# A hybrid decoder step: own products unsplit in float32 on four 32-column strips

## What was changed

The weights and the activations of the own products are no longer split. The stationary side is 32 tokens (three groups: 64 prompt tokens in two, the 8 sampled ones, with the 4 rows that the convolution needs, in a third, padded), the moving side 256 weight columns in float32, and four such matmuls write to four strips of 32 PSUM partitions each. One step now covers two pieces of weights (1024 output columns), so an own product is one unit where it was two. The full products keep the split, with a ring of 2 pairs. `w_raw` has 12 buffers, and rooms that fall empty (the split pairs, the split window, the mixer's tiles and others) take pieces later on, 30 places in all. The rows of own results lie on 128 partitions in place of 72. SCHEDULE and LATER are new.

```diff
-RAW = 7
-RING = 5
-LEAD = 4
+RAW = 12
+RING = 2
+LEAD = 3
+LANE = 32
+POS = P // LANE
+GROUPS = 3
...
+CHUNK = D // POS
...
-            def own_product(out, x, w, start, stop):
-
-                pe.matmul(out, x[0], w[0], start=start, stop=False)
-                pe.matmul(out, x[1], w[0], start=False, stop=False)
-                return pe.matmul(out, x[0], w[1], start=False, stop=stop)
...
+                for part in step.parts:
+                    for column in columns_of(what, n):
+                        p = PIECE_AT[what, column, part]
+                        if FIRST_USE[p] == s:
+                            wait_piece(pe, p)
+                    for c in range(PAIR):
+                        k = part * PAIR + c
+                        for g in step.groups:
...
+                            out = lanes_of(u, i)[:, g % 2, :]
+                            for at in range(POS):
+                                mm = pe.matmul(out[at * LANE:(at + 1) * LANE, :], own_t[:, k, g * LANE:(g + 1) * LANE], columns(what, n, part, c, at),
+                                               start=k == 0 and g != 1, stop=k == last_k, skip_group_check=True)
+                mm.then_inc(sem("step_done"), 1)
...
             for p in range(NP):
-                if p >= RAW:
-                    sp.wait_ge(sem("lo_made"), p - RAW + 1)
-                sp.dma_start(w_raw[:, p % RAW], weights[p]).then_inc(sem(f"raw_in{p % RAW}"), 16)
...
+                wait_home(sp, p)
+                sp.dma_start(weight(p), weights[p]).then_inc(sem(f"home_in{home_of[p][0]}"), 16)
...
+        homes = [(w_raw[:, i], None, 0) for i in range(RAW)]
+        for r in range(RING):
+            opens = max(FIRST_USE[p] for p in FULL_PIECES[r::RING])
+            homes += [(w_after[:, i * RING + r], ring_done(r), opens) for i in range(2)]
+        homes += [(w_in_x[:, i], full_done, LAST_FULL) for i in range(x_room)]
...
-            def y_lo(g):
-                here = slice(g * PG, (g + 1) * PG)
-                dve.wait_ge(sem("y_hi_made"), g + 1)
-                dve.tensor_tensor(y_hl[:, here, 1, :], y[:, here, :], f32(y_hl[:, here, 0, :]), ALU.subtract).then_inc(sem("y_split"), 1)
...
-                if p + LEAD < NP:
-                    make_lo(p + LEAD)
...
+                for f in SPLITS[s]:
+                    make_lo(f)
```

More of the change, by code:

```diff
@@ L168 @@
[L168 to L186, removed]
+v 0 0: k_norm 1, v_drain 0
+q 0 2: v_turn 0, v_drain 1
+v 1 0:
+q 0 3: v_turn 1, q_drain
@@ L190 @@
 pb 0 6:
[L191 to L200, removed]
-out 0 1:
[L202 to L207, removed]
+pb 0 7: pb_drain, m_turn 0, m_turn 1, m_turn 2
+out 0 0:
+out 0 1:
+out 0 2: out_drain
+out 0 3: h2_turn 0, h2_turn 1, h2_turn 2, x1_root
 ffn 0 0:
-ffn 1 0: h2_turn 1, x1_root
 ffn 0 1:
 ffn 0 2:
+ffn 0 3:
+ffn 1 0: ffn_drain 0
 ffn 1 1:
-ffn 0 3: ffn_drain 0
 ffn 1 2:
[L215 to L219, removed]
+ffn 1 3:
+ffn 2 0: ffn_drain 1
+ffn 2 1: f_turn 0, ffn_drain 2, f_turn 1
+ffn 2 2:
+ffn 2 3: ffn_drain 3
 ffn 3 0:
-ffn 3 1: f_turn 2
+ffn 3 1:
+ffn 3 2:
+ffn 3 3:
 ffn 4 0:
[L223 to L228, removed]
-ffn 5 1:
[L230 to L253, removed]
+ffn 4 1: ffn_drain 4
+ffn 4 2:
+ffn 4 3:
+ffn 5 0: f_turn 2
+ffn 5 1:
+ffn 5 2: f_turn 3, f_turn 4
+ffn 5 3:
+down 0 0: ffn_drain 5
+down 0 1: f_turn 5
 down 0 2:
-down 0 3: f_turn 10
+down 0 3:
 down 0 4:
@@ L260, with __init__, columns_of @@
 down 0 8:
[L261 to L273, removed]
-"""
+down 0 9:
+down 0 10: down_drain
+"""
+class Step:
+    def __init__(self, what, n, parts, groups):
+        self.what, self.n, self.parts, self.groups = what, n, parts, groups
+def columns_of(what, n):
+    if what == "C" or what in FULL:
+        return [n]
+    return [c for c in (2 * n, 2 * n + 1) if what != "ffn" or c < KF // 2]
 def read_schedule():
-    pieces, plan = [], []
+    steps, plan, pieces = [], [], []
     for line in SCHEDULE.strip().split("\n"):
@@ L282, in read_schedule @@
             head, line = line.split(":")
-            what, n, part = head.split()
-            pieces.append((what, int(n), int(part)))
+            what, n, parts, *groups = head.split()
+            first, last = parts.split("-") if "-" in parts else (parts, parts)
+            step = Step(what, int(n), range(int(first), int(last) + 1), [int(g) for g in (groups[0] if groups else "012")])
+            steps.append(step)
             plan.append([])
+            for part in step.parts:
+                pieces += [(what, c, part) for c in columns_of(what, step.n) if (what, c, part) not in pieces]
         for stage in line.split(","):
@@ L288, in read_schedule @@
                 plan[-1].append(tuple(int(word) if word.isdigit() else word for word in stage.split()))
[L289 to L302, removed]
-NP = len(PIECES)
-UNITS = weight_units(PIECES)
-UNIT_OF = {(what, n): u for u, (what, n, _) in enumerate(UNITS)}
+    return steps, plan, pieces
@@ new lines, with steps_of, pieces_of @@
+STEPS, PLAN, PIECES = read_schedule()
+NP = len(PIECES)
+PIECE_AT = {piece: p for p, piece in enumerate(PIECES)}
+UNITS = list(dict.fromkeys((step.what, step.n) for step in STEPS))
+UNIT_OF = {unit: u for u, unit in enumerate(UNITS)}
+def steps_of(unit, groups=range(GROUPS)):
+    return [s for s, step in enumerate(STEPS) if (step.what, step.n) == unit and any(g in step.groups for g in groups)]
+def pieces_of(step):
+    return [PIECE_AT[step.what, c, part] for part in step.parts for c in columns_of(step.what, step.n)]
@@ new lines, with split_step @@
+FIRST_USE, LAST_USE = {}, {}
+for s, step in enumerate(STEPS):
+    for p in pieces_of(step):
+        FIRST_USE.setdefault(p, s)
+        LAST_USE[p] = s
+FULL_PIECES = [p for p, (what, _, _) in enumerate(PIECES) if what in FULL]
+LAST_FULL = FIRST_USE[FULL_PIECES[-1]]
+def split_step(f):
+    here = FIRST_USE[FULL_PIECES[f]]
+    before = FIRST_USE[FULL_PIECES[f - RING]] if f >= RING else 0
+    return max(here - LEAD, before)
+SPLITS = [[f for f in range(1, len(FULL_PIECES)) if split_step(f) == s] for s in range(len(STEPS))]
@@ L344, in spare_uses @@
         "c_turn": lambda: [("c_t",)],
-        "z_turn": lambda: [("z_t", a[0])],
+        "z_turn": lambda: [("z_t", a[0], i) for i in range(2)],
         "m_turn": lambda: [("m_t", a[0])],
@@ L369, in spare_uses @@
         "y_norm": lambda: [("y_ss", a[0])],
+        "x1_root": lambda: [("x1_ss",)],
         "h2_turn": lambda: [("h2_t", a[0])],
@@ new lines, in wait_step, with wait_unit, wait_bank_read, lanes_of @@
+        def wait_step(eng, s):
+            eng.wait_ge(sem("step_done"), s + 1)
+        def wait_unit(eng, u, groups=range(GROUPS)):
+            wait_step(eng, steps_of(UNITS[u], groups)[-1])
+        def wait_bank_read(eng, u, i):
+            b, n = unit_banks[u][i]
+            eng.wait_ge(unit_read[b], n + 1)
+        def wait_unit_read(eng, u):
+            for i in range(2):
+                wait_bank_read(eng, u, i)
+        def lanes_of(u, i):
+            n = P if UNITS[u] in HALF_UNITS else CHUNK
+            return bank(u, i)[:, 0:(2 - i) * n].rearrange("p (g c) -> p g c", g=2 - i)
@@ new lines, in groups_of, with wait_attended, mixed, convolved @@
+        def groups_of(i):
+            return slice(0, 2) if i == 0 else slice(2, 3)
+        def wait_attended(eng):
+            for j in range(2):
+                wait_read(eng, ("s_pv", j))
+            for t in range(KD):
+                wait_read(eng, ("pv", t))
+        def mixed(eng):
+            eng.wait_ge(sem("y_begun"), NG)
+            wait_full(eng, ("new_state", NG - 1, 1))
+            wait_read(eng, ("x_t", NG - 1, MY_BLOCK))
+        def convolved(eng):
+            eng.wait_ge(sem("conv_done"), len(conv_order))
@@ new lines, in weight, with wait_piece, wait_home @@
+        def weight(p):
+            return homes[home_of[p][0]][0]
+        def wait_piece(eng, p):
+            h, n = home_of[p]
+            eng.wait_ge(sem(f"home_in{h}"), 16 * (n + 1))
+        def wait_home(eng, p):
+            h, n = home_of[p]
+            if n:
+                before = home_holds[h][n - 1]
+                if PIECES[before][0] in FULL:
+                    eng.wait_ge(sem("lo_made"), FULL_PIECES.index(before) + 1)
+                else:
+                    wait_step(eng, LAST_USE[before])
+            elif homes[h][1]:
+                homes[h][1](eng)
@@ L579, in per_head, with z_turned, z_part, stages @@
             return ap.unsqueeze(2).to_broadcast([rows, HG, HD])
-        def stages(p, engine):
-            return PLANS[engine][p]
+        def z_turned(key, i):
+            if i == 0:
+                return spare(key)[:, :].rearrange("p (g j t) -> p g j t", g=2, j=KD)
+            return spare(key)[:, 0:2 * P].rearrange("p (j t) -> p j t", j=KD)[:, :, 0:NS]
+        def z_part(n, i):
+            here = z_t[:, n * KD:(n + 1) * KD, :]
+            return here[:, :, 0:OWN].rearrange("p j (g t) -> p g j t", g=2) if i == 0 else here[:, :, OWN:MINE]
```

(133 more changed lines are left out.)

654 lines of the change are left out of this document (329 added, 325 removed), and 9 rows, old and new, of the table LATER.

## The computation

```python
def hybrid_layer(x, k_past, v_past, conv_state, ssm_state, p):
    h = rmsnorm(x, p['norm1_w'])
    proj = h @ p['w_in']
    q, k, v, z, xbc, dt, ga, gb = jnp.split(proj, _split_points(IN_SIZES), axis=-1)
    ...
    attn = stick_breaking_attention(q, k_all, v_all, sb_bias, past).reshape(b, T, ATTN_WIDTH)
    xbc, conv_new = causal_conv(xbc, conv_state, p['conv_w'], p['conv_b'])
    ...
    y, ssm_new = ssd_chunked(xs, dt, A, Bm, Cm, ssm_state)
    ...
    y = y.reshape(b, T, D_INNER) * jax.nn.silu(z)
    y = rmsnorm(...)
    merged = jax.nn.sigmoid(ga) * (attn @ p['w_pa']) + jax.nn.sigmoid(gb) * (y @ p['w_pb'])
    x = x + merged @ p['w_out']
    h2 = rmsnorm(x, p['norm2_w'])
    x = x + (jax.nn.silu(h2 @ p['w_gate']) * (h2 @ p['w_up'])) @ p['w_down']
```

## Where the time went without the edit

| | |
|---|---|
| time, median of 3 runs | 520.78 us (520.76 to 522.29) |
| span of the profiled execution, slowest core | 518.7 us (all cores 504.7 to 518.7) |
| TensorE (PE) busy | 475.2 us, 92% |
| VectorE (DVE) busy | 381.7 us, 74% |
| ScalarE (ACT) busy | 285.7 us, 55% |
| moved by the queue of the weights | 89.47 MB, 52.9% of 16 engines |
| chain that ended last | PE 49%, DVE 16%, DMA 8%, issue 6%, ACT 6% |
| PE busy, stretches 0-50, 50-350, 350-518 us | 34.96, 286.91, 153.35 us |
| DMA share, same stretches | 0.85, 0.27 to 0.41, 0.83 to 0.98 |
| first `pa` work to the end (the second phase) | from about 366 us |

### Profiler output for the unedited kernel

The page is one execution under the profiler, slowest core; times in us unless marked ns, Lnnn a source line. Parts: engine busy times, 40 slices in busy tenths (PEclk is TensorE's granted clock), DMA queues, the critical chain, the costliest instruction groups (busy, mean ns, idle before and its releaser), DMA issues.

```text
span 518.7 us, 7448 instructions; the slowest of 8 cores (504.7 to 518.7 us)
## 1 busy us (share of the span) xinstructions
PE 475.2 (92%) x2728; PEld 353.2 (68%) x2728; DVE 381.7 (74%) x506; ACT 285.7 (55%) x433; POOL 82.4 (16%) x137
## 2 busy tenths in 40 slices
PE   3679989999999998999999999799978989899997
PEld 3568868777898847759878887556544556456663
DVE  0585378878878664667679859667987979778985
ACT  2585466564356474315144331557665688677864
POOL 2100100303222352113125323102000000000000
PEclk9999999999996988969998999799997999899999
DMA  8977632222133233313334233649999999999993
GB/s 219 339 254 217 206 126 82 81 83 82 41 128 100 104 123 122 123 42 105 119 122 136 88 123 97 198 136 223 308 344 308 275 312 321 333 313 318 340 336 130
DMA packets 27004, 96.68 MB, mean 186 GB/s; under 512 B 3416, under 2 KB 3672, under 8 KB 26712
## 3 DMA queue, kind: packets, MB, share of 16 engines
q1 hardware_dynamic: 24648, 89.47, 52.9%
q0 software_dynamic: 1696, 6.12, 4.2%
q10 hardware_dynamic: 624, 0.61, 0.5%
HBM read 93.58 MB, written 2.61 MB: 185 GB/s over the span
## 4 chain that ended last, share of the span: by engine, by line
PE 49%; DVE 16%; DMA 8%; issue 6%; ACT 6%; POOL 0%; ACTq 0%; DVEq 0%
DMA w_raw<-weights 8%; PE product_bank L735 7%; PE product_bank L737 6%; PE product_bank L736 6%; PE product_bank L743 6%; PE product_bank L744 6%; DVE w_lo L1436 6%; PE product_bank L746 6%; DVE conv_acc L1596 3%; PE spare_bank L986 3%; ACT w_hi L1096 3%; PE spare_bank L1007 2%; DVE after L1499 2%; PE spare_bank L974 2%; PE spare_bank L998 1%
## 5 line engine op out<-in xcount | busy, mean ns | idle before, releaser
L1436 DVE TENSOR_TENSOR w_lo<-w_raw,w_hi 128x1024 fp32r<-128x1024 f32 x166 | 201.0, 1237 | 50.2 <-ACT w_hi L1096 49.7
L1096 ACT ACTIVATE w_hi<-w_raw 128x1024 fp32r<-128x1024 f32 x166 | 173.1, 1056 | 48.3 <-PE product_bank L737 21.9
L735 PE MATMUL product_bank<-w_hi,split_room 128*72 128x512 f32 (+1 forms) x268 | 112.9, 421 | 3.5 <-DVE w_lo L1436 1.3
L743 PE MATMUL product_bank<-split_room,w_hi 128*128 128x260 f32 x384 | 107.0, 298 | 4.9 <-DVE split_room L1458 4.8
L737 PE MATMUL product_bank<-w_lo,split_room 128*72 128x512 f32 (+1 forms) x268 | 109.0, 407 | 0.0
L736 PE MATMUL product_bank<-w_hi,split_room 128*72 128x512 f32 (+1 forms) x268 | 108.7, 406 | 0.0
L744 PE MATMUL product_bank<-split_room,w_hi 128*128 128x260 f32 x384 | 104.4, 292 | 0.0
L743 PEld LDWEIGHTS product_bank<-split_room,w_hi 128*128 128x128 f32 x384 | 76.3, 199 | 9.7 <-issue 7.3
L746 PE MATMUL product_bank<-split_room,w_lo 128*128 128x260 f32 x384 | 79.8, 290 | 0.0
L744 PEld LDWEIGHTS product_bank<-split_room,w_hi 128*128 128x128 f32 x384 | 76.2, 199 | 0.9 <-issue 0.5
L746 PEld LDWEIGHTS product_bank<-split_room,w_lo 128*128 128x128 f32 x384 | 61.7, 196 | 0.0
(11 more groups left out here) (225 smaller groups left out, 532.7 us busy)
## 6 DMA issues: line engine op xcount, KB each, us to landing
w_raw<-weights SPq DMA_DIRECT2D x166, 512.0 KB, 6.0
x_in<-x_t SPq DMA_DIRECT2D x4, 520.0 KB, 9.3
state_s<-state_t POOLq DMA_DIRECT2D x4, 256.0 KB, 3.6
ssm_prompt<-state POOLq DMA_DIRECT2D x4, 256.0 KB, 3.0
ssm_sample<-state_s POOLq DMA_DIRECT2D x4, 256.0 KB, 3.2
const<-consts ACTq DMA_DIRECT2D x1, 344.0 KB, 5.2
x_in<-x_own POOLq DMA_DIRECT2D x1, 288.0 KB, 6.8
x_in<-norm_w POOLq DMA_DIRECT2D x1, 288.0 KB, 9.4
```

The source lines that it names most:

```text
L735: pe.matmul(out, x[0], w[0], start=start, stop=False)
L743: pe.matmul(out, w[0], x_hl[:, k, 0, cols], start=start, stop=False)
L1096: act.activation(w_hi[:, p % RING], w_raw[:, p % RAW], ACT.Copy).then_inc(sem("hi_made"), 1)
L1436: dve.tensor_tensor(w_lo[:, p % RING], w_raw[:, p % RAW], f32(w_hi[:, p % RING]), ALU.subtract).then_inc(sem("lo_made"), 1)
```

## On the chip

Faster: a run takes 6.2% less time than it did.

| | before | after |
|---|---|---|
| median | 520.77 us (519.92 to 522.29) | 488.64 us |
| ratio to before | | 0.9375, 95% interval 0.9336 to 0.9414 |
| span of the profiled execution, slowest core | 518.7 us | 486.7 us |
| spans of all cores | 504.7 to 518.7 us | 481.2 to 486.7 us |
| median granted clock of the two dies | 0.970, 0.973 | 0.982, 0.979 |

The change makes the kernel 6.2% faster, 32 us.

A forecast was written before the change was run, and what follows sets the result against it. TensorE was taken to bound most of the span, with DMA binding alongside in the second phase. From 520.8 us, minus 10 (idling), minus 15 (load waits), plus 5 (own steps), plus 5 (drains) gave 506; predicted 505 us, range 480 to 533.

The forecast's parts named there:

- What bounds the kernel: Whole kernel: TensorE bounds most of the span; in the second phase DMA binds with it, share 0.97.
- Idle time through the splits: ScalarE and VectorE: dropping the splits of 142 pieces removes waits, about 10 us of TensorE idling.
- The price of an own step: TensorE's own products: 0.49 us a set of four strips, 2.9 us a step, some 5 us more over 71 steps.
- Loads that wait no longer: Second phase: loads run up to 30 pieces ahead during the mixer, taking away about 15 us of load waits.
- Drains and turns that lie open: Ends of pb, out and down: each now ends as one unit, exposing drains and turns, about 5 us lost.
- The rival: Own products: issue of short records at 0.07 us binds, costing 43 us, kernel at 537 us; slower had chance 0.23.

The follow-up runs named there:

- as load: Changed kernel with ten buffers, a ScalarE copy and VectorE subtraction put back for each of 142 own pieces, results unused: 560.91 us, ratio 1.0805.
- in the chain: Changed kernel with ten buffers, the 142 copies and subtractions put back, each own product also waiting for both on its pieces: 556.69 us, ratio 1.0740.

## Review

### Why the prediction was off

The prediction was 505 us, range 480 to 533, and faster at 0.71. The kernel takes 488.64 us: faster, inside the range, but by 32 us where 16 were forecast. The step that failed is the price of the own products: forecast as 5 us dearer, they took 13.9 us less of TensorE's time.

**The cause.** Dropping the split of 142 weight pieces frees ScalarE and VectorE, and their time is the largest part of the gain: with the splits shrunk to 4 columns in the kernel before it took 500.55 and 503.53 us against 518.75, 3.2% or 17 us. The second part is loads that run further ahead: with the changed kernel held to ten buffers it took 497.55 us against 517.71 (ratio 0.9587), where with its thirty places its ratio is 0.9375, 2.1% or 11 us. The third, what lies between 0.968 and 0.9587, about 5 us and hardly clear of noise, is the cheaper own product, the new order, the new layout and three more buffers together, as far as loads let them show. Strips are what makes dropping the split pay: with unsplit float32 but without strips the changed kernel took 536.54 us.

The times below of core 0 are TensorE's, from one profile of each kernel: what own matmuls took from start to start, and what it idled after its first full product.

**What bounds the kernel.** Right that it is TensorE: it is busy 94% after, and its share of the chain that ended last is 91%. That loads bind with it in the last third is half right. In the kernel before they stood close behind: they were 24.7% of the chain of that stretch on core 3, yet TensorE idled only 9.3 us after the first `pa` product on core 0. Once the products get cheaper, loads set the pace there: with the splits shrunk the DMA share was 1.00 from 390 to 470 us, and in the changed kernel 0.99 to 1.00. The stretch is also longer than the prediction had it. It took the second phase, from the first `pa` product to the end, to begin at about 366 us; the first `pa` product of core 3 starts at 359.2 us, so 98 pieces took 159.5 us and not 152.

**Idle time through the splits, forecast at 10 us.** Right in kind, too small. With the splits shrunk 17 us went. As idle time the forecast was near: on core 0 8 us of it went (27.0 to 19.1), and 14.5 with the whole change. The rest was not idle time: own and full matmuls got 5.5 us cheaper on core 0 too (208.1 + 147.8 to 205.5 + 144.9), though not one was changed. That fits the granted clock, whose mean on that core rose from 0.973 to 0.982. In the kernel before, on core 3, TensorE waited 2.82 us for a convolution tile and came back at half the clock. Windows of the kernel before there, and its timeline:

```profile
324.00:326.00 2.00, 1.44 (x9) 0.87 (x7) 1.00 (x2) 0.93 (x2) 0.21 (x1) 1.00 0.48 195
326.00:328.00 2.00, 0.00 (x0) 0.00 (x0) 1.32 (x1) 2.00 (x4) 2.00 (x2) 0.87 0.00 0
328.00:330.00 2.00, 1.75 (x6) 1.40 (x7) 2.00 (x3) 1.97 (x3) 0.20 (x1) 0.50 0.46 131
330.00:332.00 2.00, 2.00 (x6) 1.19 (x5) 2.00 (x3) 0.00 (x0) 0.00 (x0) 0.50 0.95 320
```

```profile
328.25 1.12 PE L974 MATMUL spare_bank<-const,x_in 128*128 128x128 f32 x4 [2.82 <-POOL x_in L662]
...
330.45 0.63 PE L735 MATMUL product_bank<-w_hi,split_room 128*72 128x512 f32 x1
330.87 0.63 PE L736 MATMUL product_bank<-w_hi,split_room 128*72 128x512 f32 x1
```

The column before the last two is the granted clock: 1.00, then 0.50, that is 1.2 of 2.4 GHz. An own matmul starts every 0.42 us there, where it starts every 0.235 us at full clock. So a gap can cost more than its length, and my sum counted lengths only. It does not always: on core 0 of the same profile the same wait, 2.81 us, was followed by a granted clock of 1.00. Core 3, the slowest, had a mean clock of 0.951 over 518.7 us, which is 51 us at half clock; the slowest core of after had 0.975 over 486.7 us, 24 us.

**The price of an own step (24 matmuls in six sets of four strips), forecast at 0.49 us a set, 2.9 us a step, +5 us.** This step failed, and it alone is larger than the whole miss. I took a value between full overlap (0.46 us) and the spacing of short records in the trace before (0.07 us each). (Its own arithmetic was loose: six sets of 0.49 us are 2.94 us, which over 71 steps is 8.5 us more than the old price and not 5.) A set took 0.455 us and a step 2.73 us between other work, and 0.434 and 2.60 us where steps follow each other: full overlap, with 0.054 to 0.057 us from record to record. The short records that I leaned on were 72 columns on two strips; they told of themselves and not of a floor for 256 columns on four. And I set the old price at 0.235 us a matmul, its best spacing; on core 0 the 852 own matmuls took 208.1 us, 0.244 us each. In place of +5 us the own products took 13.9 us less (208.1 to 194.2), a difference of 19 us, where the forecast was 16 us too high. 2.6 of the 13.9 us came with the shrunk splits, by the clock, and 11.3 with the strips. Not all of it reached the kernel's time: other matmuls took 4.3 us more, and in the last third the cheaper products meet the loads, at a DMA share of 0.99 to 1.00.

**Loads that wait no longer, forecast at 15 us less in the second phase.** 11 us on the slowest core with the run-ahead undone, 7 on core 0. The size is near by luck, the mechanism is not as forecast: the second phase got no shorter (155.6 us before, 157.8 after on core 0, with 11 us more of other matmuls in it), and no wait of TensorE in the kernel before names a load. With ten buffers it takes 163.6 us. So the run-ahead took away no wait that was there; it kept the loads from making one once the products were cheaper.

**Drains and turns that lie open, forecast at +5 us.** Not seen. TensorE's idle time from the first `pa` product on went from 9.3 to 7.7 us on core 0. The two turns behind pb and out wait 1.6 us each. Another half of the 7.7 us has to do with neither: see the gaps near 445 us in the last section. In the kernel before the turn behind pb waited 5.0 us on core 3, for a drain that stood behind two weight splits on VectorE.

**The rival, issue of short records at 0.07 us, 537 us.** Did not come: 0.054 to 0.057 us a record. (With 43 us for the issue in place of the 5, the prediction's sum gives some 544 us and not 537.)

**What stays open.** No run has the old order of stages with the new products, so the new order has no price of its own. It seems not to be neutral. The engine time of the splits cost 17 us in the old order, which was laid out around it, and 42 us when as much was put into the new one with ten buffers (539.33 against 497.55 us), at places that nobody had fitted to it; order and placing are not told apart. How the 5 us that neither engine time nor run-ahead explains divide between product, order, layout and buffers was not tried.

### What to carry to other kernels

When a side engine's work is dropped, count the stages that stand behind it in order, and the clock that TensorE can lose after a gap, and not only the waits for the work itself: here the products' wait for their splits cost nothing, the engines' time 17 us in one order of stages and 42 in another. Unsplit float32 pays for a narrow stationary side only with column strips, which ran 3.8 to 4.0 times as fast as one strip after the other would; without them it costs 22% more than three float32r products (3.44 against 2.82 us). A cheaper product needs loads that run further ahead, or it waits for them: here that was a third of the whole gain.

### What the runs showed of the hardware

- Float32 matmuls of 32 lanes and 256 columns on four column strips start every 0.054 us over 480 records, with a weight load each: one quarter of the 0.216 us of a record of that length on all 128 lanes. A step between other work takes 2.73 us in place of 2.60, 0.13 us more. The Trainium skill, page TensorEngine Tiling (Array Packing), Key Properties, says that changing the tiling mode drains the engine; the 0.13 us fit that, though no run here tells a drain from what else stands around such a step.
- More idle time goes with a lower clock. In the three profiles with the engine time of the splits put back, on a tile of its own, as load and in the chain, core 0 idled 47.1, 68.6 and 57.5 us at a mean granted clock of 0.953, 0.930 and 0.945, against 16.4 us and 0.978 with ten buffers alone.
- Late in the changed kernel TensorE stands twice for nothing that the profile shows (start, duration, from the chain that ended last of core 4):

```profile
443.42 1.69 issue
...
450.58 2.01 issue
```

All eight cores have two such gaps between 439 and 453 us of the span, 1.9 to 3.8 us in sum, with no wait for a semaphore in them, and each with a 16 KB packet of the queue of instructions in flight in it or just before it, at a DMA share near 1. The kernel before has none there. This queue moved 22 packets before and 43 after:

```profile
q8 instruction: 22, 0.36, 0.3%
```

```profile
q8 instruction: 43, 0.70, 0.6%
```

So the likely cause, by coincidence in time and not by a run of its own, is that twice the matmul instructions make the engine wait for its code while the loads of weights fill the DMA engines.
- Loads that bind do not bind all cores alike: with the run-ahead undone the slowest core lost 11.0 us and core 0 7.2 us.
